# The order of small products in an RWKV-7 recurrence: one head at a time, or both heads in turn on the four corners of TensorE's array

### What does this kernel compute?

```python
def wkv7_scan(r, decay, k, v, a_vec, b_vec):
    # S_t = S_(t-1) diag(w_t) + (S_(t-1) a_t) b_t^T + v_t k_t^T ;  y_t = S_t r_t
    def step(S, inp):
        r_t, w_t, k_t, v_t, a_t, b_t = inp
        sa = jnp.einsum('bhvk,bhk->bhv', S, a_t)
        S = S * w_t[:, :, None, :] + sa[..., :, None] * b_t[..., None, :] + v_t[..., :, None] * k_t[..., None, :]
        y = jnp.einsum('bhvk,bhk->bhv', S, r_t)
        return S, y
    S0 = jnp.zeros((bsz, N_HEADS, HEAD_DIM, HEAD_DIM), jnp.float32)
    _, ys = lax.scan(step, S0, xs)
    return jnp.moveaxis(ys, 0, 1)
```

### What was edited?

The Gram products of both heads are issued in one stretch, in the order BT, then KT for each token tile, each on the four corners (head, chunk) in turn; one signal at the end stands for both heads. The closing products are issued as "late g" of head 0, "late g" of head 1, and then the 48 "late" products of both heads together: for each token tile each of the three kinds on the four corners in turn, again with one signal for both heads. The sums and their operands are the same.

```diff
--- before.py
+++ after.py
@@ -2223,19 +2223,20 @@
         blocks = [(t, hs(c), slice(t * CH, (t + 1) * CH)) for t in range(TT) for c in range(2)]
         pe.wait_ge(self.A, "w BT", p)
         pe.wait_ge(self.V, "w KT", p)
-        for h, hd in enumerate(w.heads):
-            for b in (4 + h, 6 + h):
-                if b in self.free:
-                    pe.wait_ge(*self.free[b])
-            for t in range(TT):
-                for c in range(2):
-                    rhs = o["ART"][hs(h), t, :, hs(c)]
+        for b in (4, 5, 6, 7):
+            if b in self.free:
+                pe.wait_ge(*self.free[b])
+        for t in range(TT):
+            for factor, b in (("BT", 4), ("KT", 6)):
+                for h, c in ((0, 0), (1, 1), (0, 1), (1, 0)):
                     at = slice(t * P + CH * c, t * P + CH * c + CH)
-                    pe.matmul(self.bank[4 + h][hs(c), ts(t)], o["BT"][hs(h), at], rhs, True, True)
-                    m = pe.matmul(self.bank[6 + h][hs(c), ts(t)], o["KT"][hs(h), at], rhs, True, True)
-            m.then_inc(*self.T.up("w G", p, h))
+                    m = pe.matmul(self.bank[b + h][hs(c), ts(t)], o[factor][hs(h), at], o["ART"][hs(h), t, :, hs(c)], True, True)
+        m.then_inc(*self.T.up())
+        for h in range(2):
+            self.T.mark("w G", p, h)
             self.free[4 + h], self.free[6 + h] = (self.V, "w g1", p, h), (self.V, "w g2", p, h)
-            yield
+        yield
+        yield
         for h, hd in enumerate(w.heads):
             pe.wait_ge(self.V, "w w", p, h, 0)
             if h in self.free:
@@ -2288,8 +2289,9 @@
             m.then_inc(*self.T.up("w gh", p, h))
             self.free[h] = (self.A, "w gh", p, h)
             yield
+        ghs = [hd["X"].rearrange("p (t a d) -> p t a d", t=TT, a=2) for hd in w.heads]
         for h, hd in enumerate(w.heads):
-            gh = hd["X"].rearrange("p (t a d) -> p t a d", t=TT, a=2)
+            gh = ghs[h]
             pe.wait_ge(self.A, "w gh", p, h)
             for b in (0, 4, 5, 6, 7):
                 pe.wait_ge(*self.free[b])
@@ -2301,17 +2303,22 @@
                 m = pe.matmul(turned[hs(h), at], gh[c, t, 1, :], hd["G1"][c, t, 1, :], True, True)
             m.then_inc(*self.T.up("w late g", p, h))
             yield
-            pe.wait_ge(self.V, "w vectors", p)
-            for t in range(TT):
-                for c in range(2):
-                    cr, b = hs(c), self.bank[6 + c]
-                    am, an = slice(t * HD, t * HD + HD), slice(256 + t * HD, 256 + t * HD + HD)
-                    bh, kh = quarters(o["Bh"])[cr, t, hs(h)], quarters(o["Kh"])[cr, t, hs(h)]
-                    pe.matmul(b[hs(h), am], gh[cr, t, 1, :], bh, True, True)
-                    pe.matmul(b[hs(h), an], bh, gh[cr, t, 0, :], True, False)
-                    m = pe.matmul(b[hs(h), an], kh, V[cr, t, hs(h)], False, True)
-            m.then_inc(*self.T.up("w late", p, h))
-            yield
+        pe.wait_ge(self.V, "w vectors", p)
+        corners = ((0, 0), (1, 1), (0, 1), (1, 0))
+        for t in range(TT):
+            am, an = slice(t * HD, t * HD + HD), slice(256 + t * HD, 256 + t * HD + HD)
+            Bh, Kh = quarters(o["Bh"]), quarters(o["Kh"])
+            for c, h in corners:
+                pe.matmul(self.bank[6 + c][hs(h), am], ghs[h][hs(c), t, 1, :], Bh[hs(c), t, hs(h)], True, True)
+            for c, h in corners:
+                pe.matmul(self.bank[6 + c][hs(h), an], Bh[hs(c), t, hs(h)], ghs[h][hs(c), t, 0, :], True, False)
+            for c, h in corners:
+                m = pe.matmul(self.bank[6 + c][hs(h), an], Kh[hs(c), t, hs(h)], V[hs(c), t, hs(h)], False, True)
+        m.then_inc(*self.T.up())
+        for h in range(2):
+            self.T.mark("w late", p, h)
+        yield
+        yield
         self.free[4], self.free[5], self.free[0] = (self.A, "w Y", p), (self.V, "w qt", p, 0), (self.V, "w qt", p, 1)
         self.free[6], self.free[7] = (self.V, "w nc", p, 0), (self.V, "w nc", p, 1)
         yield
```

### What does the profiler show before the change?

The page is one execution under the profiler, slowest core; times in us unless marked ns, Lnnn a source line. Parts: engine busy times, 40 slices in busy tenths (PEclk is TensorE's granted clock), DMA queues, the critical chain, the costliest instruction groups (busy, mean ns, idle before and its releaser), DMA issues.

```text
span 3342.9 us, 45792 instructions
## 1 busy us (share of the span) xinstructions
PE 3046.9 (91%) x19562; PEld 2487.4 (74%) x19565; DVE 2026.2 (61%) x3130; ACT 1103.6 (33%) x1684; POOL 88.7 (3%) x100
## 2 busy tenths in 40 slices
PE   6998899998998898995989888889999999889999
PEld 5876787786766787883767778768888777678887
DVE  5856795876577794876426777655353354554353
ACT  2334331223255431222324333342122444442121
POOL 0000000000000000000001121100000001000000
PEclk8998999998998999997999887889999999999999
DMA  8761453534621444541220000213332221023222
GB/s 238 170 182 35 166 195 133 189 129 148 204 75 45 170 158 143 178 153 51 84 46 10 12 7 12 70 62 101 101 95 94 77 88 51 7 76 101 95 94 88
DMA packets 236399, 345.55 MB, mean 103 GB/s; under 512 B 19604, under 2 KB 121948, under 8 KB 236196
## 3 DMA queue, kind: packets, MB, share of 16 engines
q1 hardware_dynamic: 217780, 327.27, 30.5%
q10 hardware_dynamic: 18416, 15.36, 1.7%
HBM read 340.45 MB, written 2.15 MB: 102 GB/s over the span
## 4 chain that ended last, share of the span: by engine, by line
PE 70%; DVE 18%; ACT 5%; DMA 5%; issue 1%; SPq 0%; DVEq 0%; ACTq 0%
PE bank L141 68%; DVE w_tiles L150 3%; DVE w_low L150 3%; DVE ada_acc L162 2%; PE bank L144 2%; ACT w_high L147 1%; DMA weight_ring<-in_f_w_down 1%; DMA first_ada<-in_w_ada 1%; ACT stage L147 1%; DVE x_natural L150 1%; DVE u_low L150 1%; DMA weight_ring<-in_d_w_in 1%; DMA weight_ring<-in_f_w_up 1%; DVE x_natural L162 1%; DVE stage L150 1%
## 5 line engine op out<-in xcount | busy, mean ns | idle before, releaser
L150 DVE TENSOR_TENSOR w_low<-weight_ring,w_high 128x2048 fp32r<-128x2048 f32 (+2 forms) x212 | 463.9, 2188 | 605.4 <-ACT w_high L147 605.4
L147 ACT ACTIVATE w_high<-weight_ring 128x2048 fp32r<-128x2048 f32 (+2 forms) x212 | 388.2, 1831 | 768.7 <-DMA weight_ring<-in_mlp_down 171.6
L141 PE MATMUL bank<-u_high,w_high 128*128 128x512 f32 x1472 | 582.9, 396 | 16.0 <-DVE u_low L150 5.9
L141 PE MATMUL bank<-u_high,w_low 128*128 128x512 f32 x1472 | 575.5, 391 | 0.0
L141 PE MATMUL bank<-u_low,w_high 128*128 128x512 f32 x1472 | 575.4, 391 | 0.0
L141 PE MATMUL bank<-w_high,u_high 128*128 128x512 f32 x896 | 354.0, 395 | 11.6 <-DVE u_low L150 6.7
L141 PE MATMUL bank<-w_low,u_high 128*128 128x512 f32 x896 | 350.4, 391 | 0.0
L141 PE MATMUL bank<-w_high,u_low 128*128 128x512 f32 x896 | 350.3, 391 | 0.0
L141 PEld LDWEIGHTS bank<-u_high,w_high 128*128 128x128 f32 x1472 | 278.0, 189 | 87.3 <-DVE u_low L150 19.1
L141 PEld LDWEIGHTS bank<-u_high,w_low 128*128 128x128 f32 x1472 | 277.7, 189 | 59.0
L141 PEld LDWEIGHTS bank<-u_low,w_high 128*128 128x128 f32 x1472 | 278.2, 189 | 55.8
(11 more groups left out here) (387 smaller groups left out, 4326.7 us busy)
## 6 DMA issues: line engine op xcount, KB each, us to landing
ada_ring<-in_mod_w SPq DMA_DIRECT2D x48, 1024.0 KB, 7.5
weight_ring<-in_f_w_up SPq DMA_DIRECT2D x44, 1024.0 KB, 5.1
ada_ring<-in_w_ada SPq DMA_DIRECT2D x40, 1024.0 KB, 7.3
weight_ring<-in_mlp_up SPq DMA_DIRECT2D x32, 1024.0 KB, 5.4
weight_ring<-in_mlp_down SPq DMA_DIRECT2D x32, 1024.0 KB, 5.0
weight_ring<-in_f_w_down SPq DMA_DIRECT2D x24, 768.0 KB, 4.7
weight_ring<-in_m_w_in SPq DMA_DIRECT2D x16, 1024.0 KB, 9.7
weight_ring<-in_d_w_in SPq DMA_DIRECT2D x12, 1024.0 KB, 5.3
```

What stands on the lines that cost most here:

```text
L141: return self.e.matmul(out, l, r, start=start, stop=stop, skip_group_check=True)
L147: return self.e.activation(out, in_, f, **kw) if self.live else QUIET
L150: return self.e.tensor_tensor(out, a, b, op) if self.live else QUIET
```

### How fast was the old version?

| what | value |
| --- | --- |
| median of 3 runs | 3347.98 us (3345.4 to 3358.46) |
| span of the profiled execution | 3342.9 us, 45792 instructions |
| PE busy | 3046.9 us (91%) |
| PEld busy | 2487.4 us (74%) |
| DVE busy | 2026.2 us (61%) |
| ACT busy | 1103.6 us (33%) |
| chain that ended last | PE 70%, DVE 18%, ACT 5%, DMA 5% |
| first and last start of a w_tiles product | 1777.0 to 2155.1 us |
| PE, DVE busy from 1900 to 2000 us | 84.95, 78.20 us |

### Faster or slower?

The kernel needs nearly the same time, 0.28% more.

The changed kernel is slower by about a quarter of a per cent: 3354.81 us median (3344.79 to 3376.57, 20 runs) against 3346.18 us (3339.43 to 3358.46, 20 runs of the kernel before, among them the three of the table above). The ratio is 1.0028, 95% interval [1.0016, 1.004]. Some 2 us less were forecast; the measured time lies inside the forecast range, but it moved the other way.

A forecast was written before the change was run, and what follows sets the result against it. The change was taken to act only in the RWKV recurrence, some 380 us, bound by a chain alternating between TensorE and VectorE. 8 x (-0.3 + 0.1) = -1.6 us gave, with run scatter, 3346 us, range 3335 to 3358.

The forecast's parts named there:

- Some 2 us less: RWKV recurrence, eight pairs of heads: closing products gain, Gram products lose, in sum -1.6 us.
- the forecast range: Whole kernel: predicted time between 3335 and 3358 us, around 3346 us.
- -0.3 us per pair for the closing products: Closing products: 48 of 96 go from 60 to 51 ns on four corners, 0.4 us at best, say 0.3.
- +0.1 for the Gram products: Gram products: head 0 waits for all 32, 2.1 us against 2.00, a loss of 0.1 us per pair.
- 2.1 us for all 32: Gram products of both heads at the four-corner pace of 51 to 60 ns: 32 x 0.055 + 0.3 us.
- a longer idle time as a risk for the clock: TensorE in the recurrence: longer idle could also cost granted clock; no size of its own was given.
- The strongest opposite case: Gram products: 128 columns keep 98 ns, head 0's masks start 1.4 us later per pair, +9 us, 3357 us.
- all of it lies on the chain: Closing products: the whole 0.3 us per pair counts, since both readers wait for the last head.
- The price of 51 ns: Four-corner 64x64x64 products already in the kernel: 15 took 1.04 us, about 0.27 of it the last one's flight.
- Finishing head 1 early: Gram products: worth nothing, since VectorE is busy with head 0 and head 1's masks start only after that.

### Why the forecast missed

**The main cause.** The Gram products of head 0 now wait for the two PSUM banks of head 1 as well. VectorE empties the last of these 1.0 us after the last one of head 0, so the first Gram product starts 1.0 us later in seven of the eight pairs (the first pair waits for no bank); and behind the longer idle time TensorE's granted clock is often at half level, so that the products then take up to 3.9 us instead of 2.0. With this wait alone added to the kernel before, the kernel took 1.0048 [1.003, 1.0066] times as long. With the change kept and only the wait taken apart (16 products into the two banks that are free early, the other 16 behind), the ratio was 1.0006 [0.9992, 1.0019], where the whole change has 1.0028 [1.0016, 1.004], and the recurrence, from the first Gram product to the last closing one, took 379.1 us, for 390.8 with the change and 381.1 before. The wait is shown both by adding and by removing it. How the loss divides between the wait itself and the clock is shown in single traces only.

**The step that failed: the wait was put at nothing.** The sum had -0.3 us per pair for the closing products and +0.1 for the Gram products, and no term for the banks. The forecast said that the products' order and the moment of their signals move, and priced the signal (head 0 waits for 32 products). The diff moves a third thing, the bank waits of head 1, from behind head 0's products to ahead of them. The row that would have priced it was at hand: in the chain before, the Gram products follow one group of VectorE's closing sums (0.75 + 0.34 us), and in the program a second such group comes next.

**The pace of the Gram products was right, their clock was not.** Forecast were 2.1 us for all 32. At full clock they took 1.98 us: in three pairs of the kernel with the Gram part alone, and in all eight of the changed kernel once its idle time was filled; in the changed kernel, where the clock stood at 0.50 to 0.65 in these stretches, they took 2.9 to 3.9 us, and from the first of them to the first mask it took 11.7 us more in sum (1.6 of it in the first pair, where the wait plays no part). In place of the +0.1 us per pair the trace so has +1.5. The forecast named a longer idle time as a risk for the clock, but as an afterthought to a slower pace, and put the idle time behind the Gram products. It grew ahead of them, 1.74 to 4.13 us. Filling it with products that nobody reads kept the clock at 1.00 there, took 6.9 us off the recurrence in the trace (390.8 to 383.9), and gave a ratio of 1.0013 [1.0, 1.0026] for 1.0028. The strongest opposite case came near the measured time (3357 us for 3354.81) for a wrong reason, which is luck: it let 128 columns fail to overlap in four corners, and they do overlap.

**The gain on the closing products was mis-sized, and in most pairs it is not on the chain.** Forecast were 0.3 us per pair, and that "all of it lies on the chain". The products became 1.4 us shorter per pair (5.86 to 4.46 us), five times as much, but in the second to the seventh pair none of it counts: VectorE is still at the last pass of the previous pair's norm when they end. In the kernel before this pass ended 0.4 us after the closing products. The chain that I read was that of the first pair, which has no previous pair's norm beside it. In the last pair the closing products were on the chain as well: before, VectorE's sums followed on them,

```profile
2146.63 8.84 PE bank L141 x247
...
2155.50 0.75 DVE r_k L150 x2
```

and after, on the last pass of the norm, so that 1.0 of the 1.4 us counts there:

```profile
2173.67 0.70 DVE r_r L150
...
2174.47 0.75 DVE r_k L150 x2
```

That makes 1.4 + 1.0 = 2.4 us on the chain, which is the 8 x 0.3 us of the forecast only by luck. Against it stands the longer idle time: with the closing products alone the kernel had a ratio of 1.0013 [0.9998, 1.0028], a recurrence of 380.5 us for 381.1, and in two pairs Gram products that took 1.7 us more.

The price of 51 ns for a four-corner product of 64 columns was read in a stretch at half clock, as the busy times of the kernel before show (the last three numbers are the clock, the DMA share and GB/s):

```profile
1844.90:1848.30 3.40, 3.40 (x88) 3.40 (x83) 1.47 (x4) 0.38 (x1) 0.00 (x0) 0.50 0.02 5
```

At full clock it is about 32 ns: of the 4.46 us, the 48 products that kept their order take some 48 x 61 ns = 2.93 us (61 ns is 5.86 us by 96), and the other 48 the remaining 1.53 us. The forecast so subtracted a pace at half clock (51 ns) from one at full clock (60 ns).

**Finishing head 1 early was worth a little, not nothing.** In the first pairs VectorE was busy with head 0 until head 1 was out, as forecast. In the four last pairs of the kernel before the clock fell during head 0's products or between the heads, and VectorE waited 0.44 to 0.52 us for head 1, 1.9 us in all; the changed kernel has none of these waits. They are part of the 6.2 us that it saves between the masks and the closing products. What the other 4.3 us come from is open: the time at half clock in this stretch fell only from 101 to 98 us.

The Trainium skill, TensorE: Matmul & The Clock Gate, Part 1, says that the clock has a half and a full level and that activity decides between them. The stretches here agree as far as they go: in the kernel before, the granted clock of head 0's products was 1.00 behind idle times of 1.27 and 1.74 us; in the changed kernel it was 0.50 behind an idle time of 4.13 us, and 1.00 once that time was filled.

The Trainium skill, TensorEngine Tiling (Array Packing), Key Properties, says that different tiles of the array work in parallel. The trace agrees: 32 products on four corners in the 1.98 us that 16 took on two.

### What carries over to other kernels?

When two issue groups are joined into one, list the waits of both: the joint group starts after the latest of them and signals after its last product. Here the signal cost nothing at full clock (1.98 us for 2.00) and the wait cost more than the faster pace brought. Order the products so that those into the buffers that come free first go first. A faster stretch gains only if the chain goes through its end in the pairs that repeat, so read the chain of a middle pass of a loop, not of the first. Before a price is taken from a row, read the granted clock of that row, and count idle time ahead of a short TensorE stretch as a risk for its clock.

### What did the runs show of the hardware that was not expected?

- Products with 64 rows and 64 columns of weights, issued in turn on four corners, follow each other nearly twice as fast as in the former order with 128 moving columns: 1.98 us for 32 at full clock, against 3.41 us for the same 32 on two corners for each head (without the last one's 0.27 us, 53 against 98 ns each). With 64 moving columns they went from 61 to about 32 ns each.
- A kernel with more work on TensorE was faster: sixteen unread products per pair (3.63 us in idle time) took the recurrence from 390.8 to 383.9 us; its time at half clock went from 130 to 92 us.
- An idle time of 2.7 us ahead of the Gram products did not fix the clock behind it: with the Gram part alone the mean clock of the recurrence was 0.86, with the wait alone 0.83, at the same 2.74 us of idle time. What differs is the work behind the gap. Why the one falls more often than the other stays open.
